# Order of the group-norm sums, the S5 gate and the q projection in the mixer of a hybrid decoder layer

## The edit

Five moves. On ScalarE the square of O is issued before the table load behind the tanh, not after the softplus; the load itself gets a place of its own in the order. The sums of the squares are written into ring "w" (the pair that the S5 gate's matmuls used) instead of into two banks of ring "a", and ScalarE makes the inverse root of all four heads in one logarithm and one exponential instead of two of each; it does so before the second u copy and before the square of the S5 output, instead of after them. TensorE issues the q projection between the sums for O (27.2) and those for S5 (27.5) instead of after both. VectorE issues the S5 gate's product (20.7) before the second scan (21) instead of after it (24).

```diff
--- before.py
+++ after.py
@@ -696,7 +696,7 @@
             full(ins, "kl", b.idx)
             yield 24
             uproj(1)
-            yield 28
+            yield 27.3
             bk = take("v", "q", b.idx)
             fm(bk, 0, 128, 0)
             full(fm(bk, 128, 128, BT), "q", b.idx)
@@ -748,14 +748,13 @@
                            rhs=attT[:, par, ti, pr, :], start=(ti == 0 and pr == 0), stop=False, skip_group_check=True)
 
         def ssum(b):
+            bk = take("w", "ss", b.idx)
+            p.wait_ge(*T.at("osq", b.idx))
             for par in range(2):
-                bk = take("a", "ss", b.idx, par)
-                if par == 0:
-                    p.wait_ge(*T.at("osq", b.idx))
                 for pr in range(2):
-                    ins = mm(bk[:, pr * BT:pr * BT + b.nto], lhsT=onesb, rhs=osq[:, par, pr, 0:b.nto],
-                             start=True, stop=True)
-                full(ins, "ss", b.idx, par)
+                    c0 = (2 * par + pr) * BT
+                    ins = mm(bk[:, c0:c0 + b.nto], lhsT=onesb, rhs=osq[:, par, pr, 0:b.nto], start=True, stop=True)
+            full(ins, "ss", b.idx)
 
         def MIDG(b):
             nt_ = len(b.otiles)
@@ -1168,7 +1167,7 @@
             nt = b.nto
             a.wait_ge(*T.at("full", "o", b.idx))
             if not b.first:
-                a.wait_ge(*T.at("full", "ss", b.idx - 1, 1))
+                a.wait_ge(*T.at("full", "ss", b.idx - 1))
             O = bank("o", "o", b.idx).rearrange("p (g t) -> p g t", g=4)[:, :, 0:nt]
             actv(osq.rearrange("p a b c -> p (a b) c")[:, :, 0:nt], O, AF.Square).then_inc(*T.up("act_mid", ("osq", b.idx)))
 
@@ -1176,12 +1175,11 @@
             nt = b.nto
             if not b.first:
                 a.wait_ge(*T.at("mixg", b.idx - 1))
-            for par in range(2):
-                a.wait_ge(*T.at("full", "ss", b.idx, par))
-                r = rs[:, par, :, 0:nt]
-                seq("act_mid", actv(r, bank("a", "ss", b.idx, par).rearrange("p (r t) -> p r t", r=2)[:, :, 0:nt],
-                                    AF.Ln, bias=eps_t, scale=1.0 / 128), ("free", "ss", b.idx, par))
-                actv(r, r, AF.Exp, scale=-0.5).then_inc(*T.up("act_mid", ("rs", b.idx)))
+            a.wait_ge(*T.at("full", "ss", b.idx))
+            r = rs.rearrange("p a b c -> p (a b) c")[:, :, 0:nt]
+            seq("act_mid", actv(r, bank("w", "ss", b.idx).rearrange("p (g t) -> p g t", g=4)[:, :, 0:nt],
+                                AF.Ln, bias=eps_t, scale=1.0 / 128), ("free", "ss", b.idx))
+            actv(r, r, AF.Exp, scale=-0.5).then_inc(*T.up("act_mid", ("rs", b.idx)))
 
         def MIDG(b):
             if b.first:
@@ -1223,11 +1221,11 @@
                 for q in (2, 3):
                     yield 24.5 + 0.8 * (q - 2)
                     kmask(q)
-            yield 25 if not b.first else 26
+            yield 22.5 if not b.first else 26
             if b.first:
                 a.wait_ge(*T.at("CA"))
             osq_(b)
-            yield 27.5
+            yield 26.2
             rs_(b)
 
         def MIDS(b):
@@ -1253,6 +1251,7 @@
                 a.wait_ge(*T.at("gv2", b.idx - 1))
             W = bank("w", "glu", b.idx).rearrange("p (f t) -> p f t", f=4)[:, :, 0:nt]
             actv(tz[:, :, 0:nt], W, AF.Tanh, scale=0.5).then_inc(*T.up("act_back", ("free", "glu", b.idx), ("gtanh2", b.idx)))
+            yield 22.7
             if b.idx < LAST:
                 seq("act_back", actv(warm, one_t, AF.Ln))
             yield 27
@@ -1733,7 +1732,7 @@
 
         def BACK(b):
             nt = b.nto
-            yield 24
+            yield 20.7
             v.wait_ge(*T.at("gtanh2", b.idx))
             v.wait_ge(*T.at("gv", b.idx))
             z, gvv = tz[:, :, 0:nt], gv[:, :, 0:nt]
```

## What the kernel has to compute

```python
def rms_norm(x, g):
    xf = x.astype(jnp.float32)
    y = xf * lax.rsqrt(jnp.mean(xf * xf, axis=-1, keepdims=True) + EPS)
    return (y * g.astype(jnp.float32)).astype(x.dtype)

# hybrid_layer
    proj = h @ w_in
    q, k, v, g, gk_lr, u = jnp.split(proj, cuts, axis=-1)
    ...
    o_gla = jnp.concatenate(outs, axis=1)              # gated linear attention, 4 heads of 128
    o_gla = rms_norm(o_gla, gla_norm).reshape(bsz, length, D_GLA)
    o_gla = (o_gla * jax.nn.silu(g.astype(f32))).astype(x.dtype)

    y5, h_re, h_im = s5_scan(u, s5r0, s5i0, s5_a_re, s5_a_im, s5_b_re, s5_b_im,
                             s5_c_re, s5_c_im, s5_d, s5_log_dt)
    y5 = jax.nn.gelu(y5)
    y5 = y5 * jax.nn.sigmoid(y5 @ w_s5_glu.astype(f32))
    y5 = rms_norm(y5, s5_norm).astype(x.dtype)

    mix = jnp.concatenate([o_gla, y5], axis=-1) @ w_o
    x = x + rms_norm(mix, g_post_mix)
```

## The kernel as it stood

| what | before |
|---|---|
| time, median of 3 runs (lowest to highest) | 989.64 us (989.1 to 990.9) |
| the profiled execution: its time | 990.47 us |
| the profiled execution: span of the slowest core, of all cores | 988.9 us, 983.0 to 988.9 us |
| PE (TensorE matmul) busy | 861.0 us (87%) |
| DVE (VectorE) busy | 521.3 us (53%) |
| ACT (ScalarE) busy | 480.1 us (49%) |
| POOL (GpSimd) busy | 79.6 us (8%) |
| 100 to 430 us, most of the mixer: PE busy | 291.17 of 330.00 us |
| 100 to 430 us: DVE busy | 289.05 of 330.00 us |
| 100 to 430 us: ACT busy | 225.43 of 330.00 us |

### Profiler output for the unedited kernel

How to read it: one execution, slowest core, us unless ns; L and a number is a source line. 1 busy time by engine, 2 the same in 40 slices (tenths; PEclk the granted TensorE clock), 3 DMA queues, 4 the chain that set the end, 5 groups by cost and what they waited for, 6 DMA issues and landing times.

```text
span 988.9 us, 18691 instructions; the slowest of 8 cores (983.0 to 988.9 us)
## 1 busy us (share of the span) xinstructions
PE 861.0 (87%) x6752; PEld 486.6 (49%) x6752; DVE 521.3 (53%) x885; ACT 480.1 (49%) x852; POOL 79.6 (8%) x149
## 2 busy tenths in 40 slices
PE   0476888889898988936899999999999999999997
PEld 0354656466665746623444444444444444444465
DVE  5677788898988889858224213321233203311223
ACT  5677676776867677446444512442135312421223
POOL 3002111202111120200004000000000000000000
PEclk9986989999898999977999999999999999999999
DMA  8727365455555654593838923120121102200121
GB/s 261 246 87 120 111 142 131 86 166 100 132 96 137 135 101 120 103 269 139 240 150 137 215 59 108 64 65 1 58 92 43 43 1 85 86 1 1 43 86 66
DMA packets 43485, 106.93 MB, mean 108 GB/s; under 512 B 5089, under 2 KB 18546, under 8 KB 42242
## 3 DMA queue, kind: packets, MB, share of 16 engines
q1 hardware_dynamic: 28562, 83.18, 25.8%
q0 software_dynamic: 14112, 19.93, 14.6%
q10 hardware_dynamic: 720, 2.62, 0.9%
HBM read 102.94 MB, written 34.23 MB: 139 GB/s over the span
## 4 chain that ended last, share of the span: by engine, by line
PE 66%; DVE 13%; ACT 8%; DMA 6%; issue 6%; DVEq 0%; SPq 0%; ACTq 0%
PE bankA L918 16%; PE bankV L918 15%; PE pairW L971 9%; PE pairO L971 8%; PE bankA L659 5%; DMA x1r<-x_scratch 3%; DMA wst<-w_in 3%; DVE tp L1681 2%; PE pairO L905 2%; PE bankV L659 2%; PE bankA L672 2%; DVE X L1685 2%; PE pairW L905 1%; PE pairW L885 1%; DVE tq L1683 1%
## 5 line engine op out<-in xcount | busy, mean ns | idle before, releaser
L1777 DVE TENSOR_TENSOR actT<-sgt,bankV 128x512 bf16<-128x512 f32 (+1 forms) x110 | 66.3, 607 | 241.7 <-PE bankV L918 167.0
L1311 ACT ACTIVATE sgt<-bankA 128x512 f32<-128x512 f32 (+1 forms) x110 | 58.6, 533 | 170.6 <-PE bankA L918 161.9
L918 PE MATMUL bankA<-h2T,wgA 128*128 128x512 bf16 (+1 forms) x440 | 91.6, 351 | 4.7 <-ACT sgt L1311 4.7
L918 PE MATMUL bankV<-h2T,wuA 128*128 128x512 bf16 (+1 forms) x440 | 90.4, 348 | 0.2 <-DVE actT L1777 0.2
L918 PE MATMUL bankA<-h2T,wgB 128*128 128x512 bf16 (+1 forms) x440 | 89.9, 347 | 0.0
L918 PE MATMUL bankV<-h2T,wuB 128*128 128x512 bf16 (+1 forms) x440 | 89.9, 347 | 0.0
L659 PE MATMUL bankA<-hT,win 128*128 128x256 bf16 (+3 forms) x648 | 80.9, 285 | 7.9 <-ACT vb L1098 5.6
L659 PEld LDWEIGHTS bankA<-hT,win 128*128 128x128 bf16 (+1 forms) x648 | 63.3, 104 | 20.4 <-issue 10.1
L918 PEld LDWEIGHTS bankA<-h2T,wgA 128*128 128x128 bf16 x440 | 39.8, 99 | 46.3 <-issue 6.7
L1792 DVE SCALAR_TENSOR_TENSOR ot<-pairW,fst,gpf_row 128x1024 f32<-128x1024 f32 x8 | 10.3, 1283 | 97.0 <-ACT fst L1369 97.0
L918 PEld LDWEIGHTS bankV<-h2T,wuA 128*128 128x128 bf16 x440 | 40.0, 98 | 42.6 <-issue 1.6
(11 more groups left out here) (314 smaller groups left out, 1480.3 us busy)
## 6 DMA issues: line engine op xcount, KB each, us to landing
x_scratch<-xf SPq DMA_DIRECT2D x17, 512.0 KB, 4.4
x1o<-x_scratch SPq DMA_DIRECT2D x17, 512.0 KB, 4.2
wst<-w_in SPq DMA_DIRECT2D x8, 1032.0 KB, 8.8
xt<-xp SPq DMA_DIRECT2D x16, 512.0 KB, 6.5
xf<-xp SPq DMA_DIRECT2D x16, 512.0 KB, 6.3
yp<-ot SPq DMA_DIRECT2D x16, 512.0 KB, 2.9
x1r<-x_scratch SPq DMA_DIRECT2D x13, 512.0 KB, 4.8
wg_bf<-w_gate POOLq DMA_DIRECT2D x32, 176.0 KB, 3.8
```

The costliest lines, as they stand in the source:

```text
L918: ins = mm(bk[:, 0:ng], lhsT=wt[half][:, kt, c0:c0 + 128], rhs=h2T[:, kt, 0:ng], start=kt == 0, stop=kt == 7)
L1311: actv(sgt[ff % 2][:, 0:ng], bank("a", "gate", gi, ff)[:, 0:ng], AF.Silu).then_inc(*T.up("act_ffn", ("free", "gate", gi, ff), ("sgt", gi, ...
L1777: tt(actT[:, ff, 0:ng], sgt[ff % 2][:, 0:ng], bank("v", "up", gi, ff)[:, 0:ng], ALU.mult).then_inc(*T.up("dve_ffn", ("free", "up", gi, ff) ...
```

## Measured

The kernel now needs 0.64% more time.

The changed kernel takes 996.88 us (median of 4 runs: 996.1, 996.38, 997.38 and 1131.24) against 989.78 us (989.1 to 990.9). Without the run of 1131.24 us the ratio is 1.0064, 95% interval 1.0047 to 1.0081: it is slower by about 0.6%.

A forecast was written before the change was run, and what follows sets the result against it. It took TensorE and VectorE together to bound the mixer's middle, with the change acting on a ScalarE chain. Gains of 0.1 to 0.3 us a block, about 1 us over seven blocks, gave 989 us, range 984 to 995.

The forecast's parts named there:

- a tilt to faster: Whole kernel: faster by over 0.2% at chance 0.36, within 0.2% at 0.34, slower by over 0.2% at 0.30.
- the square of O would start about 1.3 us after the tanh: ScalarE: the square of O starts at about 302.4 us, the tanh at 301.12 us; before, 3.96 us after it.
- sqb would start 8.1 us and the S5 sums 9.2 us after it: ScalarE and TensorE: sqb starts near 309.2 us instead of 306.54, the S5 sums near 310.3 us instead of 308.43.
- tB would come 0.3 to 0.8 us later: ScalarE: tB, the inverse root for S5, comes 0.3 to 0.8 us later, behind the square, roots and u copies.
- Merging the roots: ScalarE: two pairs of root steps become one pair, saving about 0.6 us by estimate.
- TensorE waits again, about 2 to 3 us: TensorE, between the q projection and the S5 sums: a wait of about 2 to 3 us.
- is out of the way: GpSimd's product, moved about 1.6 us earlier, clears the start of mixs, which should end near 314.0 us as now.
- the output projection, held by the k projection, could start about 0.9 us earlier: TensorE: the output projection, held by k until about 315.2 us, could start near 314.3 us.
- VectorE had some 0.4 us of slack in the rest of the block: VectorE, rest of the block: with some 0.4 us of slack, it passes on 0.1 to 0.3 us a block.
- The rival for a slower result: Low clock on the output projection plus a late scan 2, giving 996 us; slower by over 0.2% had chance 0.30.
- the low clock would fall on the output projection: TensorE: the new wait, 2 us later, puts the low clock on the output projection, losing about 1 us a block.
- VectorE's gate product would hold the second scan by 0.4 us: VectorE: the gate product holds scan 2 up by 0.4 us, the second part of the 996 us case.

## Review

### Why the prediction was right or wrong

The main cause of the slower time is the place of the roots for O on ScalarE, in front of the second u copy and of sqb, the square of the S5 output. sqb, the S5 sums and the root tB come later by it: tB ends 11.08 us after the tanh instead of 9.95. VectorE can't start mixs, the S5 half of what the output projection reads, without tB. GpSimd's product of the roots and the silu gate starts 1.45 us earlier by the same move and falls on a tq of VectorE (a step of the S5 output), which takes 2.35 us instead of 0.42. Together they make mixs start 12.12 us after the tanh instead of 10.27. As the product no longer holds mixs itself, mixg, the attention half, is 0.92 us late; the second output tile waits for mixg, and everything behind it moves: the block from tanh to tanh grew from 43.40 to 44.33 us (here and below medians over all cores with a mean granted clock of 0.94 or more, in five steady blocks each).

With the roots alone put back, tB ended at 9.99 us and mixs started at 10.31 us, but the block was 44.51 us, as TensorE, with q done early, had nothing to do for 3.95 us and began the output projection at half clock. With the roots and the q projection put back, the block was 43.78 us and the mean span of these cores 984.0 us, where the changed kernel has 991.4 us and the kernel before 985.1 us.

Of the two ways the late tB is the greater one. With GpSimd's product cut to 8 of 1024 columns in both kernels, the block of the changed one was 43.92 us, with mixs waiting for tB, against 42.98 us: 0.94 us, as much as with the product. The product holds VectorE for about 0.4 us of the block in either kernel, so moving it gave nothing back. Up to 0.3 us of the 0.94 may belong to the product, as the S5 sums ran slower in the cut kernel (1.01 us instead of 0.66); the share isn't known better than that. A product in a bad place costs time without a late tB as well: with the square of O put back besides the roots and q, it fell on Hpb, the last step of the S5 output (2.43 us instead of 0.69), and the block was 44.13 us.

The forecast was 989 us, range 984 to 995, with a tilt to faster. Point by point:

- That the square of O would start about 1.3 us after the tanh, that sqb would start 8.1 us and the S5 sums 9.2 us after it: right (1.41, 8.04 and 9.25 us). Reading the order of one engine's queue and adding the durations of the rows worked to 0.1 us.
- That tB would come 0.3 to 0.8 us later: a term sized too small. It came 1.13 us later. Merging the roots saved 0.44 us of ScalarE (2.16 us instead of 2.60) where 0.6 us was counted. And "TensorE waits again, about 2 to 3 us" was 3.97 us.
- That GpSimd's product, moved 1.6 us earlier, "is out of the way", and that mixs ends as now: this is the step that failed. The product did move by 1.45 us and did stop stretching mixs, but it was put on the next VectorE instruction that reads two SBUF tensors, so the time that this should have given back never came. VectorE ended mixs 13.79 us after the tanh instead of 12.88. Nor was there as much to win as mixs's 2.26 us suggest: in the block that was read, 1.34 of the product's 2.13 us ran while VectorE waited for tB anyway.
- That the output projection, held by the k projection, could start about 0.9 us earlier: wrong, and read from a block that isn't typical. In that block it started 14.05 us after the tanh, behind k. The median over all cores is 13.24 us in the kernel before and 13.94 us in the changed one, where it waits for mixs in every block.
- That VectorE had some 0.4 us of slack in the rest of the block and would pass on 0.1 to 0.3 us of the gain: wrong, as there was no gain and no slack. The block is the start of the second output tile plus 26.16 to 26.30 us in all 290 blocks measured in the eight kernels, and in the kernel before that tile already started 0.15 us after mixg had ended in 34 of 40 blocks. What VectorE loses ahead of mixg has nothing to go into.
- The rival for a slower result, 996 us, was that the low clock would fall on the output projection, at about 1 us a block, and that VectorE's gate product would hold the second scan by 0.4 us. It had the time and, for most of it, not the mechanism. The clock was low on the output projection in 7 of 40 steady blocks, 6 of them in the second interval from tanh to tanh; in the others the tile started 0.15 us behind mixg, as before, and they lost about 0.9 us all the same. It was low in every block only when the roots were put back and q was left early. The gate product shows as a wait of 0.52 us for the tanh, but with it put back behind the second scan the block was 44.25 us, 0.1 us less: the softplus, late behind the square of O, holds the same place.

The Trainium skill, in "SBUF — State Buffer", the section on two separate sides, says that VectorE and GpSimd share one pair of SBUF ports under "an exclusive lock, not a bandwidth split", and that VectorE's instructions with two SBUF inputs meet it against a GpSimd instruction that reads SBUF; whichever starts first has it for the whole instruction. The traces agree: tq (2.35 us instead of 0.42), Hpb (2.43 instead of 0.69) and mixs (2.25 to 2.97 instead of 1.67) were held only when they started behind the product, and a tp that had started 0.17 us ahead of it kept its 0.69 us.

Open: whether the q projection moved ahead costs anything while the roots are early (no run has q alone put back); in most steady blocks the output projection waits for mixs and is at full clock, but in the second interval it isn't. Open is also what the shared pair of banks and the merged roots cost or gain by themselves. The last 0.4 us a block, with roots and q put back, is argued and not shown: the softplus and the scan that reads it stay 0.58 us late, so VectorE is at work when GpSimd's product starts, which then takes 2.47 us instead of 2.13 and ends that much later on mixs. Open too is interval 7, where the FFN begins: it became 2.6 us shorter in the changed kernel and 3.9 us shorter with the roots and q put back (48.59 us instead of 52.50, mean of eight cores), which is why that kernel is slightly faster than before although its steady blocks are 0.4 us longer. The chain there ends in the transfers of x1, 16.78 us before and 14.67 us in the changed kernel on core 2, and no run took it apart.

### What to carry to other kernels

An instruction of an engine that is off the path still lands somewhere: before moving what releases it, look which instruction of its neighbour it will run beside, and prefer the place where the neighbour waits anyway. When an early result is put ahead of a late one on a serial engine, the late one's chain grows by all that was put ahead (here 2.2 us of roots), so ask first who waits for which. And check what is really waited for at the end of the block: here a freed bank (mixg), not the work on TensorE that had been cleared away. Look at several blocks for that: the one read here was one of 6 in 40 in which TensorE's own work held the second output tile.

### What the runs showed of the hardware that had not been expected

- A GpSimd product of 2.1 to 2.5 us lengthens one VectorE instruction that starts behind it by 1.74 or 1.93 us: the instruction (0.69 or 0.42 us long by itself) ended 0.55 or 0.28 us behind GpSimd. GpSimd is held as well: its product took 2.50 us when a VectorE instruction was under way and 2.13 us when VectorE was idle at its start.
- With a gap in TensorE's work of 3.95 us ahead of the output projection, its first matmuls had 0.50 of the clock (four in 1.87 us instead of 1.03); with one of 2.42 us, behind q and k at full clock (3.66 us), they had 1.00.
- A time on TensorE can vary without the kernel's time: with the roots and q put back, q and k took 3.66 to 6.20 us in blocks that were otherwise alike, and these blocks were all 43.75 to 43.85 us long (intervals 3 to 6).
